# Scatter matrices of a routed expert layer: turned on TensorE, or compared from spread slot codes on VectorE

## The diff under test

The scatter matrix is no longer the turned gather matrix. Once, ahead of the steps, VectorE makes four diagonal matrices of the tokens' codes, TensorE multiplies them by a matrix of ones, so that every partition holds all tokens' codes, and ScalarE copies them to SBUF (`CODES_SPREAD`). In each even step VectorE compares them with the slot number of its partition (`own_slot`, raised by 128 for each pair), in two instructions, between the hidden rows' products and the copy of the turned hidden rows; in the last step it does so behind that copy. The turns of the hidden rows no longer wait for the scatter matrix. The gather matrices have two buffers in place of three. In the branch for overfull windows two semaphores are merged with others.

```diff
-            def pick_turn(p):
-                for t in range(TT):
-                    last = nc.tensor.transpose(TURNED[:, t * P:(t + 1) * P], PICK_F[:, p // 2 % 3, t, p % 2 * P:(p % 2 + 1) * P], ident)
-                last.then_inc(sem("pick_turned"), 1)
+            def spread_codes():
+                pe.wait_ge(sem("codes_diag"), 1)
+                mm(up_bank(1), ones, CODES_DIAG.rearrange("p c t q -> p (c t q)"), start=True, stop=True).then_inc(sem("codes_spread"), 1)
...
             def hidden_turn(e):
                 pe.wait_ge(sem("hidden_rows"), 2 * (e + 1))
-                if e == 0:
-                    pe.wait_ge(sem("slot_gates_taken"), 1)
-                if e % 2 == 1:
-                    pe.wait_ge(sem("pick_T"), e // 2 + 1)
+                if e == 0 or e < NEXP - 1 and (e + 1) % PER_GROUP == 0:
+                    pe.wait_ge(sem("slot_gates_taken"), (e + 1) // PER_GROUP + 1)
...
                     gate_and_up(s)
+                if s == 0:
+                    spread_codes()
                 if s < NEXP and s % PER_GROUP == 0:
                     slot_gates(s // PER_GROUP)
-                if s >= 2 and s % 2 == 0:
-                    pick_turn(s // 2 - 1)
...
+                if s == 0:
+                    act.wait_ge(sem("codes_spread"), 1)
+                    A(CODES_SPREAD.rearrange("p c q -> p (c q)"), up_bank(1), ACT.Copy).then_inc(sem("codes_taken"), 1)
...
             pick_rows(1)
+            for c in range(2):
+                for t in range(TT):
+                    ins = V_.tensor_scalar(CODES_DIAG[:, c, t, :], ident, code[:, 2 * t + c:2 * t + c + 1], None, ALU.mult)
+            ins.then_inc(sem("codes_diag"), 1)
+            own_slot = st[:, 165:166]
+            link(V_.tensor_reduce(own_slot, tab("strict")[:, 0:P], AX.X, ALU.add))
+            link(V_.tensor_scalar(own_slot, own_slot, -1.0, P - 1.0, ALU.mult, ALU.add))
...
+            def scatter_matrix(p):
+                if p == 0:
+                    dve.wait_ge(sem("codes_taken"), 1)
+                else:
+                    dve.wait_ge(sem("scattered"), 2 * p)
+                    link(V_.tensor_scalar(own_slot, own_slot, float(P), None, ALU.add))
+                link(V_.tensor_scalar(PICK_T, CODES_SPREAD[:, 0, :], own_slot, None, ALU.is_equal))
+                V_.scalar_tensor_tensor(PICK_T, CODES_SPREAD[:, 1, :], own_slot, PICK_T, ALU.is_equal, ALU.add).then_inc(sem("pick_T"), 1)
...
                     dve.wait_ge(sem("slot_gates"), s // PER_GROUP + 1)
-                    if s >= 2:
-                        dve.wait_ge(sem("pick_turned"), s // 2)
                     V_.tensor_copy(SLOT_GATES[:, s:s + PER_GROUP], TURNED[:, SEQ + s:SEQ + s + PER_GROUP]).then_inc(sem("slot_gates_taken"), 1)
-                if s >= 2 and s % 2 == 0:
-                    p = s // 2 - 1
-                    dve.wait_ge(sem("pick_turned"), p + 1)
-                    if p >= 1:
-                        dve.wait_ge(sem("scattered"), 2 * p)
-                    V_.tensor_copy(PICK_T, TURNED[:, 0:SEQ]).then_inc(sem("pick_T"), 1)
...
                                          up_bank(s)[WIN:P, own].rearrange("q (p k) -> q k p", k=2), ALU.mult).then_inc(sem("hidden_rows"), 1)
+                if s >= 2 and s % 2 == 0 and s < NEXP:
+                    scatter_matrix(s // 2 - 1)
                 if s >= 1:
...
                     V_.tensor_copy(HIDDEN[:, e % 2].rearrange("p j q -> p (j q)"), TURNED[:, 0:2 * P]).then_inc(sem("hidden_T"), 1)
+                    if s == NEXP:
+                        scatter_matrix(PAIRS - 1)
```

More of the change, by code:

```diff
@@ L353, in block_pair_kernel @@
         HIDDEN = at(0, 2, 2, P)
-        PICK = arena_r[:, 2048:3584].rearrange("p (b t n) -> p b t n", b=3, t=TT)
+        PICK = arena_r[:, 2048:3072].rearrange("p (b t n) -> p b t n", b=2, t=TT)
+        CODES_SPREAD = at(3072, 2, SEQ)
+        CODES_DIAG = at(7584, 2, TT, P)
         PICK_F = PICK.bitcast(F32)
@@ L1238, in gather @@
                         for t in range(TT):
-                            last = mm(dst[:, i * GROUP_SLOTS:(i + 1) * GROUP_SLOTS], v[:, t, k * P:(k + 1) * P], PICK[:, g % 3, t, :],
+                            last = mm(dst[:, i * GROUP_SLOTS:(i + 1) * GROUP_SLOTS], v[:, t, k * P:(k + 1) * P], PICK[:, g % 2, t, :],
                                       start=(v is XH and i == 0 and t == 0), stop=(v is x_low and t == TT - 1), skip_group_check=True)
@@ L1247, in gate_and_up @@
                     pe.wait_ge(sem("hidden_rows"), 2 * (e - 1))
+                if e == 1:
+                    pe.wait_ge(sem("codes_taken"), 1)
                 for k in range(KT):
@@ L1272, in slot_gates @@
                     for t in range(TT):
-                        last = mm(TURNED[:, SEQ + e:SEQ + e + 2], PICK_F[:, g % 3, t, pair * P:(pair + 1) * P], GATES[:, t, e:e + 2],
+                        last = mm(TURNED[:, SEQ + e:SEQ + e + 2], PICK_F[:, g % 2, t, pair * P:(pair + 1) * P], GATES[:, t, e:e + 2],
                                   start=(t == 0), stop=(t == TT - 1), skip_group_check=True)
@@ L1356, in _ @@
                         last = nc.tensor.transpose(PG[:, k // 2, k % 2 * SEQ + t * P:k % 2 * SEQ + (t + 1) * P], XN3[:, t, k * P:(k + 1) * P], ident)
-                last.then_inc(sem("rest_x_turned"), 1)
-                pe.wait_ge(sem("rest_x"), 1)
+                last.then_inc(sem("rest_turned"), 1)
+                pe.wait_ge(sem("rest_rows"), 2)
                 for i in range(TT * NEXP):
@@ L2283, in pick_rows @@
                     dve.wait_ge(sem("late_in"), 96)
-                if g >= 3:
-                    dve.wait_ge(sem("gathered"), 4 * (g - 2))
-                    dve.wait_ge(sem("pick_turned"), 2 * (g - 2))
+                if g >= 2:
+                    dve.wait_ge(sem("gathered"), 4 * (g - 1))
+                    dve.wait_ge(sem("slot_gates"), g - 1)
                 for t in range(TT):
-                    ins = V_.tensor_scalar(PICK[:, g % 3, t, :], IOTA, codes[:, g, 2 * t:2 * t + 1], None, ALU.is_equal)
+                    ins = V_.tensor_scalar(PICK[:, g % 2, t, :], IOTA, codes[:, g, 2 * t:2 * t + 1], None, ALU.is_equal)
                 link(ins)
                 for t in range(TT):
-                    ins = V_.scalar_tensor_tensor(PICK[:, g % 3, t, :], IOTA, codes[:, g, 2 * t + 1:2 * t + 2], PICK[:, g % 3, t, :],
+                    ins = V_.scalar_tensor_tensor(PICK[:, g % 2, t, :], IOTA, codes[:, g, 2 * t + 1:2 * t + 2], PICK[:, g % 2, t, :],
                                                   ALU.is_equal, ALU.add)
@@ L2334, in _ @@
                     up_made_wait(dve, s)
+                    if s == 0:
+                        dve.wait_ge(sem("codes_spread"), 1)
                     for half in range(2):
@@ L2369, in _ @@
                 rest_link(V_.tensor_tensor(late_gates, late_gates, OVER, ALU.mult))
-                dve.wait_ge(sem("rest_x_turned"), 1)
+                dve.wait_ge(sem("rest_turned"), 1)
                 for k in range(KT):
@@ L2373, in _ @@
                                            ALU.mult, ALU.add)
-                ins.then_inc(sem("rest_x"), 1)
+                ins.then_inc(sem("rest_rows"), 1)
                 for i in range(TT * NEXP):
@@ L2378, in _ @@
                     V_.tensor_tensor(REST_HROW, SL[:, 0, :], PG[:, 1, :], ALU.mult).then_inc(sem("rest_hidden"), 1)
-                    dve.wait_ge(sem("rest_turned"), i + 1)
+                    dve.wait_ge(sem("rest_turned"), i + 2)
                     V_.tensor_copy(REST_HIDDEN, PG[:, 2, :].rearrange("p (k q) -> p k q", k=4)).then_inc(sem("rest_hidden_T"), 1)
```

## The program it belongs to

```python
def hier_moe(h, w_rg, b_rg, w_re, b_re, w1, w3, w2):
    ...
    g_sel = jnp.argmax(lg, axis=-1)
    ...
    top_v, top_i = lax.top_k(le_g, TOP_K_IN_GROUP)        # 2 of 4
    w_top = jax.nn.softmax(top_v, axis=-1) * w_grp
    ...
    def expert_step(acc, xs):
        w1e, w3e, w2e, ge = xs                              # 1024x512, 1024x512, 512x1024
        y = (jax.nn.silu(t @ w1e) * (t @ w3e)) @ w2e
        return acc + ge[:, None] * y, None
    acc, _ = lax.scan(expert_step, jnp.zeros_like(t), (w1, w3, w2, gates))
```

## Where the time went without the edit

| | |
|---|---|
| median of 3 runs | 1072.54 us (1071.35 to 1077.53) |
| profiled execution, its span | 1074.03 us, 1072.1 us |
| TensorE busy | 993.1 us (93%) |
| VectorE busy | 529.6 us (49%) |
| ScalarE busy | 424.6 us (40%) |
| chain that ended last | TensorE 80%, VectorE 11%, DMA 3%, ScalarE 2% |
| stretch 830 to 1060 us | TensorE 214.06 us busy, VectorE 56.31, ScalarE 48.72 |
| DMA from 870 to 1030 us | 420 to 423 GB/s |

### Its profile

The page is one execution under the profiler, slowest core; times in us unless marked ns, Lnnn a source line. Parts: engine busy times, 40 slices in busy tenths (PEclk is TensorE's granted clock), DMA queues, the critical chain, the costliest instruction groups (busy, mean ns, idle before and its releaser), DMA issues.

```text
span 1072.1 us, 13926 instructions
## 1 busy us (share of the span) xinstructions
PE 993.1 (93%) x5609; PEld 735.3 (69%) x5609; DVE 529.6 (49%) x713; ACT 424.6 (40%) x625; POOL 154.6 (14%) x97
## 2 busy tenths in 40 slices
PE   5999999878999999998999989998898999999992
PEld 5997888656998988987799846676675444343331
DVE  5656654773654543545517417777546222222224
ACT  4546754423454433434534425555232322222111
POOL 4010000000000000000187934454000000000000
PEclk9999999988999999999999999999987999999998
DMA  9746653448554765656364432225797699999991
GB/s 303 248 139 201 195 193 105 132 166 303 197 175 144 271 236 192 240 184 209 118 197 156 160 115 64 96 89 206 287 349 318 262 422 421 421 421 421 422 380 41
DMA packets 84674, 246.60 MB, mean 230 GB/s; under 512 B 4419, under 2 KB 8282, under 8 KB 72190
## 3 DMA queue, kind: packets, MB, share of 16 engines
q1 hardware_dynamic: 82224, 240.20, 61.1%
q0 software_dynamic: 1408, 4.00, 1.3%
q10 hardware_dynamic: 974, 1.45, 0.4%
HBM read 244.59 MB, written 1.05 MB: 229 GB/s over the span
## 4 chain that ended last, share of the span: by engine, by line
PE 80%; DVE 11%; DMA 3%; ACT 2%; issue 2%; POOL 1%; SPq 0%; DVEq 0%; POOLq 0%; ACTq 0%
PE gemm_ps L1256 10%; PE gemm_ps L772 8%; PE gemm_ps L774 7%; PE gemm_ps L776 7%; PE gemm_ps L773 7%; PE gemm_ps L778 7%; PE gemm_ps L777 7%; PE gemm_ps L1297 6%; DVE w_lo L457 2%; PE mix_ps L772 2%; PE mix_ps L773 2%; PE mix_ps L774 2%; DMA ring<-in_w_out_dram 2%; PE gemm_ps L957 2%; PE mix_ps L1307 1%
## 5 line engine op out<-in xcount | busy, mean ns | idle before, releaser
L451 ACT ACTIVATE w_hi<-ring 128x1024 fp32r<-128x1024 f32 (+2 forms) x222 | 227.4, 1035 | 253.5 <-PE gemm_ps L778 95.3
L457 DVE TENSOR_TENSOR w_lo<-ring,w_hi 128x1024 fp32r<-128x1024 f32 (+2 forms) x174 | 203.8, 1187 | 173.9 <-ACT w_hi L451 173.1
L772 PE MATMUL gemm_ps<-w_hi,acts 128*128 128x512 f32 (+2 forms) x448 | 178.0, 397 | 14.2 <-DVE w_lo L457 6.2
L776 PE MATMUL gemm_ps<-acts,w_hi 128*128 128x256 f32 x640 | 184.8, 289 | 4.2 <-DVE acts L1833 3.0
L778 PE MATMUL gemm_ps<-acts,w_lo 128*128 128x256 f32 x640 | 181.8, 284 | 0.0
L777 PE MATMUL gemm_ps<-acts,w_hi 128*128 128x256 f32 x640 | 181.7, 284 | 0.0
L774 PE MATMUL gemm_ps<-w_hi,acts 128*128 128x512 f32 (+2 forms) x448 | 173.1, 386 | 0.0
L773 PE MATMUL gemm_ps<-w_lo,acts 128*128 128x512 f32 (+2 forms) x448 | 172.6, 385 | 0.0
L457 POOL TENSOR_TENSOR w_lo<-ring,w_hi 128x1024 fp32r<-128x1024 f32 x48 | 122.6, 2570 | 88.5 <-ACT w_hi L451 88.5
L776 PEld LDWEIGHTS gemm_ps<-acts,w_hi 128*128 128x128 f32 x640 | 123.6, 193 | 9.6 <-issue 6.2
L777 PEld LDWEIGHTS gemm_ps<-acts,w_hi 128*128 128x128 f32 x640 | 123.5, 193 | 1.3 <-issue 1.2
(11 more groups left out here) (362 smaller groups left out, 1323.5 us busy)
## 6 DMA issues: line engine op xcount, KB each, us to landing
ring<-in_w_in_dram SPq DMA_DIRECT2D x56, 1024.0 KB, 5.2
ring<-in_w_mod_dram SPq DMA_DIRECT2D x24, 1024.0 KB, 5.4
ring<-in_w_ffn_in_dram SPq DMA_DIRECT2D x20, 1024.0 KB, 5.2
late_ring<-in_w_exp_down_dram SPq DMA_DIRECT2D x20, 1024.0 KB, 18.1
late_ring<-in_w_exp_gate_dram SPq DMA_DIRECT2D x18, 1024.0 KB, 16.4
late_ring<-in_w_exp_up_dram SPq DMA_DIRECT2D x18, 1024.0 KB, 14.7
ring<-in_w_ffn_out_dram SPq DMA_DIRECT2D x11, 1024.0 KB, 9.4
ring<-in_w_exp_up_dram SPq DMA_DIRECT2D x9, 1024.0 KB, 18.5
```

The lines of the kernel that those rows point to most:

```text
L451: nc.scalar.activation(part(w_hi, u), raw_unit(u), ACT.Copy).then_inc(hi_made, 1)
L457: eng.tensor_tensor(part(w_lo, u), raw_unit(u), part(w_hi, u), ALU.subtract).then_inc(lo_made[unit["maker"]], 1)
L772: mm(dst, xh, wh, start=a_, stop=False, skip_group_check=True)
L776: mm(dst, wh, xh, start=a_, stop=False, skip_group_check=True)
```

## Measured

Change in run time: +0.77%.

The kernel takes 1082.39 us after the change (median of 9 runs, 1081.15 to 1083.71), against 1072.54 us before (median of 9 runs, 1069.66 to 1078.34). The ratio is 1.0077, with a 95% interval of 1.0059 to 1.0095: slower by 0.6 to 1.0%. The ratio goes by the means of the runs, 1073.95 and 1082.29 us, which lie 8.3 us apart; the medians lie 9.85 us apart. The profiled executions have spans of 1080.5 and 1072.1 us, 8.4 us apart; this is the difference that is taken apart here.

A forecast was written before the change was run, and what follows sets the result against it. Expert-stage steps were taken as bound by TensorE, even ones by Silu, VectorE's order, then the down product. 3.6 + 0.9 - 1.0 = +3.5 us, plus half a microsecond for the clock: 1076.5 us, range 1071.5 to 1081.

The forecast's parts named there:

- Each even step, in which a pair's scatter matrix is made, gets longer on VectorE: Expert stage, even steps: three VectorE instructions, about 1.05 us, delay the copy before the down product; 3.6 us over seven steps.
- Step 14: The even step shown in the expert stage: products start about 0.16 us earlier, three instructions follow; loss about 0.9 us.
- the steps that gather: Three even steps that also gather and now wait for ScalarE's eviction: estimated loss 0.5 to 0.7 us.
- those that take slot gates: Three even steps with slot gates, where VectorE starts later: estimated loss 0.3 us.
- The turns leave TensorE: Even steps: two turns leave TensorE and a 0.43 us copy leaves VectorE; products start only about 0.16 us earlier.
- Spreading costs 0.9 us once: Spreading the tokens' codes adds, by estimate, 0.9 us on TensorE once.
- the last step gains 1 us: Last step: the 0.44 us copy ahead of the hidden rows' turn goes, with that step's waits about 1 us.
- The clock adds half a microsecond: Longer pauses of TensorE may lower its clock once more; half a microsecond added to the sum.
- The strongest way to the other side: VectorE's comparisons overlap, the copy still ends with ScalarE's eviction, the turns and last step are gained: 1070 us.

## Afterwards

### Why the prediction held in its direction and was short in its size

The change made the kernel 0.77% slower, 8.3 us by the ratio, where 3.5 us were summed and 4 forecast. The stated range ended at 1081 us: the time by the ratio, 1080.8 us, is just inside it, the median of 1082.39 us is 1.4 us above it. The larger chance, 0.63, had been put on a time within 0.5% of the kernel before, and 0.30 on what came. The main cause of the measured outcome is where VectorE makes the scatter matrix: three instructions, about 1.05 us with the gaps, between the hidden rows' products and the copy of the turned hidden rows, for which the down product waits. With them there, the even steps of the expert stage are 4.3 us longer in all, and behind the longer pauses of TensorE two more down products ran at the lower clock, another 3.3 us. With these instructions moved behind that copy, and everything else of the change left in, the kernel took 1071.76 us, 0.998 of the kernel before (0.996 to 1.0001).

- *Each even step, in which a pair's scatter matrix is made, gets longer on VectorE.* This was right in kind and size. Step 14 was put at 0.9 us and lost 0.93; the steps that gather were put at 0.5 to 0.7 and lost 0.63 to 0.81; those that take slot gates were put at 0.3 and lost 0.38 to 0.39. The sum was 3.6 us and is 4.3. Adding three such instructions to the kernel before lengthened its even steps by 7.2 us in all.
- *The turns leave TensorE.* It was right that this gains little: the 0.43 us copy lay beside Silu, so VectorE's products start right behind Silu now, 0.03 us after its end, and the step still ends with VectorE.
- *Spreading costs 0.9 us once, the last step gains 1 us.* Measured were 0.86 and 1.02 us. They cancel.
- *The clock adds half a microsecond.* This is the term that was mis-sized. The mechanism had been named, longer pauses of TensorE, but no row stood behind the half microsecond. One slow down product costs 1.7 us (5.35 against 3.65 us in the kernel before), and there were three more, which cost about as much as the longer steps: four down products take 5.21 to 5.35 us instead of 3.6, where one did before, and the two additional ones ahead of the last and the last one itself add 1.69, 1.65 and 1.53 us, 4.9 us in all. The last of the three does not come from the place of the instructions: with them behind the copy everywhere that product still took 5.38 us. In the pause ahead of the fourteenth expert's down product, 2.81 us long, TensorE did nothing, and from 1037.5 to 1041.2 us the granted clock was 0.54; from 1038 to 1040 it was 0.50, the 1.2 GHz level. When products whose results nobody uses filled these pauses, the even steps stayed as long as they were to 0.01 us, no down product was slow and the kernel took 1074.40 us (1.001 of the kernel before, 0.9988 to 1.0032).
- *What the sum did not have.* In the profiled executions the work ahead of the expert stage ended 1.07 us later, and VectorE started 1.69 us sooner behind the last scatter products (after a pause of 1.29 us, against 2.98). The first is within what that work varies: it ended 2.1 us later in the kernel before with three instructions added in later steps than in the kernel before itself. The second is not tied to the change either: the kernel before with three instructions added, whose code at this place is that of the kernel before, ran these products at the lower clock (3.68 us against 2.11) and VectorE still started 2.11 us after their start, against 2.93 us in the kernel before. Why it waited so long there stays open. That the two partly cancel is luck.
- *The strongest way to the other side,* that the copy still ends with ScalarE's eviction and the time is 1070 us, did not come about: the copy ended 0.9 us behind the eviction in step 10 (at 981.58 against 980.64 us). With the instructions behind the copy it did: in step 10 the copy ended at 974.74 and the eviction at 974.90 us, and the kernel took 1071.76 us.

The Trainium skill, "TensorE: Matmul & The Clock Gate", Part 1, says that the array's clock is passed at one of two rates, 1.2 or 2.4 GHz, by how busy TensorE has been. The rows agree: 0.50 and 1.00 of full speed, the low level behind a pause. Which pause is followed by a drop stays open: after the change a pause of 1.88 us had one behind it in step 6 and one of the same length in step 10 had none, and the pause of 2.43 us in the last step had one. The kernel before had 2.52 and 0.52 us there, with the turning of the hidden rows between them, and no drop; with three instructions added it had 2.53 and 0.52 us, and the clock was at 0.50 already in the turning between them. The one slow down product of the kernel before, in step 12, stood behind waits of only 0.78 and 0.87 us. So longer pauses went with more drops here, but the lengths seen do not tell which pause brings one.

### What to carry to other kernels

Work that runs "beside" another engine still stands in the program order of its own engine: look for what waits next in that order, and put the new work behind the instruction that the bottleneck engine waits for. A pause of TensorE inside a busy stage has to be priced with the clock of the products behind it; here a pause longer by 1 to 2 us cost up to another 1.7. Ahead of such a change it is worth seeing which pauses become one long one: in step 14 the turning of the hidden rows had stood between waits of 0.61 and 0.87 us, and after the change it stood ahead of a single one of 2.81 us. That such a split by itself keeps the clock up is not shown.

### What the runs showed of the hardware that was not expected

Useless products can pay: filling the pauses with 256-column products added 50 matrix instructions and made the changed kernel 8 us faster by the medians (1082.39 to 1074.40 us); by the durations of the slow down products alone it is 6.6 us, of which slower scatter products at the end take 0.9 us back.

The clock also differs from run to run in work that is the same. In the kernel before, the spreading of the gate row and the gathers ahead of the expert stage ran so (chain, start us, us, what):

```profile
832.20 1.35 PE gemm_ps L1137 x2
833.55 2.02 PE mix_ps L1239 x16
```

and in the kernel that differs from it only from step 2 on:

```profile
832.13 2.00 PE gemm_ps L1137 x2
834.13 3.56 PE mix_ps L1239 x16
```

The same products took 2.2 us longer in the second, and started at nearly the same time. The Trainium skill, "TensorE: Matmul & The Clock Gate", Part 1, says of a kernel's start that the number of slow matmuls of the same kernel varies from run to run; the rows agree, and show it in the middle of a kernel. A difference of two microseconds between two single profiles is therefore no evidence on a change, and the slow products have to be counted before steps are compared.

Last, the weights' DMA stood at 420 to 423 GB/s from 870 to 1030 us and was not on the stage's chain before. With the instructions behind the copy, TensorE came so early that it waited 0.4 us for the last expert's weights and, it seems, another 1.16 us for their second halves: in this profile the next limit of the stage stood about 2 us away, since TensorE came to that expert 2.3 us sooner than in the kernel before.
